# Running part of the input projection inside the token mixers of a two-layer decoder trunk

### What is the reference?

```python
for i in range(DEPTH):
    if i % 2 == 0:
        q, k, v, z, b, a, qm = jnp.split(x @ gdn_w_in, ...)      # 3072 + 16 + 512 columns
        mix = gated_deltanet(q, k, v, z, b, a, ...)              # z is used last: rms_norm(o) * silu(z)
    else:
        q, k, v, qm = jnp.split(x @ sb_w_in, ...)
        mix = stick_breaking(q, k, v)                            # v is used last: att @ v
    mem_o = memory_attention(qm, mem, mem_w_kv[i])               # km, vm = split(mem @ w_kv)
    y = jnp.concatenate([mix, mem_o], -1) @ w_out[i]
    x = layer_norm(ALPHA * x + y, ...)
    f = peer(x, ...)   # top-k of sub-key scores -> 32 experts; gelu(x . u[e]) * gate, summed over v[e]
    x = layer_norm(ALPHA * x + f, ...)
```

### What does the change do?

The first 8 groups of a unit's input projection (q, k and v of DeltaNet; q and k of stick-breaking) stay where they were. The other 6 (z and the memory queries of DeltaNet; v and the memory queries of stick-breaking), and for unit 0 also the four groups of the memory's keys and values, are cut into 32 pieces each, of one matmul of 128 rows by 256 columns, and the pieces are set between the steps of the mixer (and, in DeltaNet, of the memory attention): `fill` on TensorE, `evict` on ScalarE. They accumulate in two banks of `acc`. So `acc` isn't free for the expert sums of units 0 to 2, and there VectorE sums all 32 rows of a token without TensorE. As `XT` must now live through the mixer, the mixers' scratch moves to the half of `X` that belongs to the unit. Unit 0 and 1 load these rows from the input after the mixer; unit 2 and 3 first store them to a DRAM buffer and load them back after the mixer (2 MB each way). The last doubling step of the inverse in DeltaNet leaves out a product that nobody reads, the work between the projection groups moves to earlier groups, and the weights of the cost list change (DeltaNet's "P" and "TPU" 2.8 to 2.3; stick-breaking's "z", "later" and "sbo" 1.68 to 3.4 in unit 2 and 2.15 in unit 3; memory attention 1.67 to 1.5).

```diff
-    NPROJ = 14
+    NFIRST = 8
...
+    def heads_ahead(u):
+
+        return 2 if UNITS[u][1] else 3
+
+    FILLS, FILL, TARGETS = [], {}, []
+    HEAD_BEATS, MEMORY_BEATS = 15, 8
+    for u, (l, f) in enumerate(UNITS):
+        z, qm = [("z", u, i) for i in range(4)], [("qm", u, i) for i in range(2)]
+        kv = [("kv", 0, w) for w in range(NKV)] if u == 0 else []
+        v = [("v", u, i) for i in range(4)]
+        FILLS.append(z[:2] + kv + z[2:3] + qm + z[3:] if l % 2 == 0 else v + qm)
+        for name in FILLS[u]:
+            FILL[name] = len(FILL)
+        total = PIECES * len(FILLS[u])
+        if l % 2 == 0:
+            beats = HQ * HEAD_BEATS
+            early = [(total - PIECES) * (b + 1) // beats for b in range(beats)]
+            TARGETS.append(early + [total - PIECES + PIECES * (b + 1) // MEMORY_BEATS for b in range(MEMORY_BEATS)])
+        else:
+            TARGETS.append([PIECES] + [PIECES + (total - PIECES) * (b + 1) // (2 * H) for b in range(2 * H)])
+
+    def finished(u, beat):
+
+        before = TARGETS[u][beat - 1] // PIECES if beat else 0
+        return FILLS[u][before:TARGETS[u][beat] // PIECES]
...
-    ON_DVE = [8, 8, 8, 0]
+    ON_PE = [False, False, False, True]
     SLOT_COUNT = TU * SLOTS
-    DIAG_SLOTS = [n for n in range(len(UNITS) * SLOT_COUNT) if n % GROUP >= ON_DVE[n // SLOT_COUNT]]
+    DIAG_SLOTS = [n for n in range(len(UNITS) * SLOT_COUNT) if ON_PE[n // SLOT_COUNT]]
...
-        kbT, Kp, Vp, Lm = (half_bank(XT, i) for i in range(4))
+        own = [X[:, TU * f:TU * f + TU, :].rearrange("p t d -> p (t d)") for f in range(HALVES)]
+        kbT_of, Kp_of, Vp_of, Lm_of = ([half_bank(a, i) for a in own] for i in range(4))
...
+        spill = nc.dram_tensor("spill", (HALVES, P, TU, D), F32, kind="Internal").ap()
...
+            def own_rows(u):
+
+                f = UNITS[u][1]
+                src = spill[f] if UNITS[u][0] else xr[:, TU * f:TU * f + TU, :]
+                sp.dma_start(X[:, TU * f:TU * f + TU, :], src).then_inc(x_landed, 16)
+
+            def put_away(u):
+
+                f = UNITS[u][1]
+                was_read(sp, "norm_b", 1, u - HALVES, 3)
+                sp.dma_start(spill[f], X[:, TU * f:TU * f + TU, :]).then_inc(spilled, 16)
...
+                if name[0] == "proj" and name[2] == 1 and UNITS[name[1]][0]:
+                    put_away(name[1])
+                if name[0] == "out" and name[2] == 1:
+                    u = name[1]
+                    full(sp, *(("mo", u, MH - 1) if UNITS[u][0] == 0 else ("sbo", u, H - 1)))
+                    if UNITS[u][0]:
+                        sp.wait_ge(spilled, 16 * (UNITS[u][1] + 1))
+                    own_rows(u)
+                if name == ("out", 0, 2):
+                    sp.dma_start(X[:, TU:NT, :], xr[:, TU:NT, :]).then_inc(x_next_landed, 16)
...
+            def fill(u, beat):
+
+                for i in range(TARGETS[u][beat - 1] if beat else 0, TARGETS[u][beat]):
+                    name = FILLS[u][i // PIECES]
+                    half, k = divmod(i % PIECES, KT)
+                    g = FILL[name]
+                    w = W[:, LOADS[name] % 2, :].rearrange("p (k c) -> p k c", c=WCOLS)
+                    ps = sub(fill_bank(*name), 2)[:, half, :]
+                    if half == 0 and k == 0:
+                        weights(*name)
+                        if name[0] == "kv":
+                            pe.wait_ge(mem_landed, 16)
+                        if g >= 2:
+                            pe.wait_ge(fill_read[g % 2], g // 2)
+                    a = memT_of[0] if name[0] == "kv" else xT
+                    cols = slice(half * P, half * P + P)
+                    if name[0] == "v" or name[0] == "kv" and name[2] >= NKV // 2:
+                        last = pe.matmul(ps, a[:, k, cols], w[:, k, :], start=(k == 0), stop=(k == KT - 1))
+                    else:
+                        last = pe.matmul(ps, w[:, k, cols], a[:, k, :], start=(k == 0), stop=(k == KT - 1))
+                    if half == 1 and k == KT - 1:
+                        last.then_inc(fill_done, 1)
...
+                fill(u, beat + 2)
...
+                    fill(u, beat + 5 + 2 * n)
                     for h in range(2):
                         ps = sub(group("TPU", u, j, n, h))
                         was_read(pe, "P", u, j, n, h)
-                        for t in range(TU):
-                            pe.matmul(ps[:, t, :], TT[:, h, 1, t, :], sub(Pm)[:, 2 * h + t, :], start=True, stop=True)
+                        if n + 1 < len(LEVELS):
+                            for t in range(TU):
+                                pe.matmul(ps[:, t, :], TT[:, h, 1, t, :], sub(Pm)[:, 2 * h + t, :], start=True, stop=True)
                         for t in range(TU):
                             last = pe.matmul(ps[:, TU + t, :], sub(Pm)[:, 2 * h + t, :], TT[:, h, 1, t, :], start=True, stop=True)
                         done(last)
+                    fill(u, beat + 6 + 2 * n)
...
+                fill(u, 0)
                 later(0)
                 for h in range(H):
+                    fill(u, 1 + 2 * h)
                     if h + 1 < H:
                         later(h + 1)
+                    fill(u, 2 + 2 * h)
+                    fill_was_read(pe, "v", u, h // 2)
                     pe.wait_ge(att_exp, H * f + h + 1)
                     ps = group("sbo", u, h)
                     for s in range(2 * nb):
                         lo = P if s == 2 * nb - 1 else 0
-                        last = pe.matmul(ps[:, lo:T], sbv[:, s, h * P:h * P + P], sb_z[h % AHEAD][:, s, lo:T],
+                        last = pe.matmul(ps[:, lo:T], sbv[:, s, h * P:h * P + P], sb_z[f][h % ahead][:, s, lo:T],
                                          start=(s == 0), stop=(s == 2 * nb - 1))
                     done(last)
-                    if h + AHEAD < H:
...
-                n, i, D_ = u * SLOT_COUNT + k, k % GROUP, ON_DVE[u]
-                if i < D_ - 1:
+                if not ON_PE[u]:
                     return
-                if i == D_ - 1:
-
-                    pe.wait_ge(v_freed[(n - 1) % RING], (n - 1) // RING + 1)
-                    a = ident[:, :]
-                else:
-                    d = DIAG_SLOTS.index(n)
-                    pe.wait_ge(diag_made, d + 1)
-                    pe.wait_ge(v_landed[n % RING], 16 * (n // RING + 1))
-                    a = diag[:, d % DIAGS, :]
-                first = k % SLOTS == max(D_ - 1, 0)
-                if first and n >= SLOTS:
-                    pe.wait_ge(acc_read, n // SLOTS)
+                n = u * SLOT_COUNT + k
+                d = DIAG_SLOTS.index(n)
+                pe.wait_ge(diag_made, d + 1)
+                pe.wait_ge(v_landed[n % RING], 16 * (n // RING + 1))
+                a = diag[:, d % DIAGS, :]
+                first = k % SLOTS == 0
+                if first and d:
+                    pe.wait_ge(summed, d // SLOTS)
...
+            def evict(u, beat):
+
+                f = UNITS[u][1]
+                for name in finished(u, beat):
+                    what, i = name[0], name[2]
+                    func = ACT.Copy
+                    if what == "z":
+                        dst, func = zT[:, 2 * i:2 * i + 2, :], ACT.Silu
+                    elif what == "qm":
+                        dst = qmT[:, 2 * i:2 * i + 2, :]
+                    elif what == "v":
+                        dst = sbv[:, TU * f:TU * f + TU, WCOLS * i:WCOLS * i + WCOLS]
+                    elif i < NKV // 2:
+                        dst = KM[:, 2 * i:2 * i + 2, :]
+                    else:
+                        dst = VM[:, :, WCOLS * (i - NKV // 2):WCOLS * (i - NKV // 2) + WCOLS]
+                    act.wait_ge(fill_done, FILL[name] + 1)
+                    act.activation(dst, sub(fill_bank(*name), 2), func).then_inc(fill_read[FILL[name] % 2], 1)
...
+                dve.wait_ge(x_landed, 16 * (u + 1))
...
             def expert_value(u, k):
 
-                n, i = u * SLOT_COUNT + k, k % GROUP
-                if i >= ON_DVE[u]:
+                n, i = u * SLOT_COUNT + k, k % SLOTS
+                if ON_PE[u]:
                     return
                 dve.wait_ge(v_landed[n % RING], 16 * (n // RING + 1))
-                a, c = VR[:, n % RING, :], coef[:, (n // GROUP) % 2, i:i + 1]
+                a, c = VR[:, n % RING, :], coef[:, (n // GROUP) % 2, k % GROUP:k % GROUP + 1]
                 if i == 0:
...
             def expert_sum(u, t):
                 n = TU * u + t
                 m = SLOTS * (n + 1) - 1
-                dve.wait_ge(v_freed[m % RING], m // RING + 1)
                 dve.wait_ge(dot_made, SLOTS * (n + 1))
                 a = X[:, TU * UNITS[u][1] + t, :]
-                dve.scalar_tensor_tensor(out=a, in0=a, scalar=ALPHA, in1=acc[:, :, :].rearrange("p c n -> p (c n)"),
-                                         op0=ALU.mult, op1=ALU.add).then_inc(acc_read, 1)
-                dve.wait_ge(acc_read, n + 1)
```

(118 more changed lines are left out.)

151 lines of the change are left out of this document (96 added, 55 removed), and 2 rows, old and new, of the table SHARE.

### Where does the old version spend its time?

One profiled execution on the slowest core, in us unless ns is written; L12 is line 12 of the kernel. 1 busy time (PEld: TensorE's weight loads), 2 busy tenths in 40 slices (PEclk: granted clock), 3 DMA queues, 4 the chain that ended last, 5 costly groups with the idle time before them and its releaser, 6 DMA issues. The chain is left out here.

```text
span 3007.5 us, 26813 instructions
## 1 busy us (share of the span) xinstructions
PE 2498.7 (83%) x10692; PEld 1987.1 (66%) x10692; DVE 1670.5 (56%) x2458; ACT 514.3 (17%) x917; POOL 715.6 (24%) x554
## 2 busy tenths in 40 slices
PE   8999887999997777989996758699996698448687
PEld 7888776888886655868785536578874586313233
DVE  0221542117658886566456787527468877765453
ACT  0131222011411223010100241011015301010101
POOL 1000000000332221321234344201333443144441
PEclk9999877999997777979998868899997797779998
DMA  5433000424896655866599978825997798389996
GB/s 211 187 140 126 1 1 21 162 101 168 304 424 225 233 200 200 347 260 238 230 390 399 414 271 335 321 85 218 394 421 273 294 387 341 146 328 422 382 422 246
DMA packets 91723, 771.91 MB, mean 257 GB/s; under 512 B 10128, under 2 KB 10192, under 8 KB 10320
## 3 DMA queue, kind: packets, MB, share of 16 engines
q0 software_dynamic: 73728, 536.90, 45.4%
q1 hardware_dynamic: 17872, 233.29, 19.8%
HBM read 765.96 MB, written 4.19 MB: 256 GB/s over the span
## 5 line engine op out<-in xcount | busy, mean ns | idle before, releaser
L575 PE MATMUL banks<-XT,W 128*128 128x256 f32 x4096 | 898.7, 382 | 6.5 <-ACT XT L986 6.5
L575 PEld LDWEIGHTS banks<-XT,W 128*128 128x128 f32 x4096 | 785.5, 192 | 120.5 <-issue 15.3
L1605 DVE CUSTOM_DVE_ANT_0 UR<-UR,X 128x2048 f32<-128x2048 f32 x256 | 588.0, 2299 | 271.8 <-DMA UR<-in_peer_u,idx 264.4
L529 POOL DMA_INDIRECT VR<-in_peer_v,idx x256 | 362.6, 1417 | 1069.3 <-DVE VR L1629 807.9
L529 POOL DMA_INDIRECT UR<-in_peer_u,idx x256 | 341.7, 1335 | 1152.2 <-DVE gate L1595 832.9
L1629 DVE SCALAR_TENSOR_TENSOR VR<-VR,coef 128x2048 f32<-128x2048 f32 x168 | 394.7, 2350 | 108.8 <-DMA VR<-in_peer_v,idx 100.0
L916 PE MATMUL acc<-VR,diag 128*128 128x512 f32 x512 | 240.4, 618 | 137.3 <-issue 72.6
L583 PE MATMUL banks<-W,MIX 128*128 128x256 f32 x1536 | 340.2, 385 | 11.3 <-DVE MIX L1415 6.7
L583 PEld LDWEIGHTS banks<-W,MIX 128*128 128x128 f32 x1536 | 296.2, 193 | 56.3 <-issue 16.2
L916 PEld LDWEIGHTS acc<-VR,diag 128*128 128x128 f32 x512 | 95.9, 196 | 277.3 <-issue 227.6
L916 PE MATMUL acc<-VR,ident 128*128 128x512 f32 x192 | 112.8, 743 | 93.2 <-DVE VR L1629 81.4
(11 more groups left out here) (221 smaller groups left out, 2414.8 us busy)
## 6 DMA issues: line engine op xcount, KB each, us to landing
W<-in_gdn_chunks SPq DMA_DIRECT2D x28, 2048.0 KB, 8.2
W<-in_sb_chunks SPq DMA_DIRECT2D x28, 2048.0 KB, 11.4
W<-in_out_chunks SPq DMA_DIRECT2D x32, 1536.0 KB, 9.6
W<-in_query_chunks SPq DMA_DIRECT2D x16, 2048.0 KB, 8.5
W<-in_kv_chunks SPq DMA_DIRECT2D x8, 2048.0 KB, 8.8
R<-in_mem_turned SPq DMA_DIRECT2D x2, 2048.0 KB, 9.5
X<-in_x SPq DMA_DIRECT2D x1, 4096.0 KB, 18.2
UR<-in_peer_u,idx POOLq DMA_INDIRECT x256, 11.2
```

The lines of the kernel that those rows point to most:

```text
L529: pool.indirect_dma_start(ring[:, n % RING, :], None, rows, bass.IndirectOffsetOnAxis(idx[:, u % 2, t, s:s + 1], 0)).then_inc(landed[n % R ...
L575: last = pe.matmul(sub(ps, 2)[:, b, :], w[:, k, b * P:b * P + P], src[:, k, :], start=(k == 0), stop=(k == kt - 1))
L1605: dve.tensor_tensor_reduce(a, a, X[:, TU * UNITS[u][1] + k // SLOTS, :], 1.0, 0.0, ALU.mult, ALU.add, hdot[:, gi, k % GROUP:k % GROUP + 1] ...
```

### How long did it take before?

| | |
|---|---|
| time, median of 3 runs | 3011.41 us (3004.75 to 3011.87) |
| the profiled execution | 3009.95 us, span 3007.5 us |
| TensorE (PE) matmul busy | 2498.7 us, 83% |
| weight loads (PEld), overlapping PE | 1987.1 us, 66% |
| VectorE (DVE) busy | 1670.5 us, 56% |
| ScalarE (ACT) busy | 514.3 us, 17% |
| GpSimd (POOL) busy | 715.6 us, 24% |
| mean granted clock of TensorE | 0.887 of full |
| DMA traffic | 771.91 MB, mean 257 GB/s |

### Did it help?

Run time went down by 5.3%.

The changed kernel takes 2848.97 us (median of 4 runs, 2847.36 to 2852.61) against 3011.05 us before: ratio 0.9468, 95% interval 0.9451 to 0.9484. It is 162 us faster.

A forecast was written before the change was run, and what follows sets the result against it. TensorE was taken to bound the projections, while in the mixers it waits for VectorE. From 3011 us, 352 gross (unit gains of 65, 74, 74 and 59, identity work 80) came off and 120 went back: 2780 us, range 2680 to 2890.

The forecast's parts named there:

- Unit 0: Unit 0's projection and mixer: 140 us leave the projection, the mixer takes 75 us longer, a gain of 65 us.
- Unit 1: Unit 1's projection and mixer: 84 us leave the projection, the mixer grows by 10 us, a gain of 74 us.
- Units 2 and 3: Their projections and mixers: 84 us moved in each, mixers grow by 10 and 25 us, gains of 74 and 59 us.
- Identity matmuls: TensorE's 112.8 us of identity matmuls and 81.4 us waiting for value sums go; 80 us counted, those in mixers being slack.
- Given back: Gathers in less time, rows put away and fetched again, expert rows in a denser chain: 120 us charged.
- The last stretch: After unit 3's routing products: the prediction lists no separate gain or loss there.
- The way to the other side: All four mixers, VectorE-bound, stretch by the 392 us moved, gathers arrive late: 3050 us; chance of slower 0.06.

### Why was the prediction right in its direction and range, and missed the gain of layer 1?

The forecast was 2780 us, range 2680 to 2890: 352 us gained gross, 120 given back. The kernel came to 2849 us, in the range, 69 us above the likeliest case. The 120 us were one lump for all units, and what it had to cover lay mostly in layer 1; that the time fell in the range owes something to that lump and isn't a sign that each stage was read rightly.

**The main cause of the gain: the first layer's DeltaNet mixers had idle TensorE time, and the moved projection groups fill it.** The DeltaNet units gained 139 of the 162 us, 74 in unit 0 and 65 in unit 1. With the moved groups of these two mixers (all but the last of each) run as one block ahead of the mixer, all else as in the changed kernel, the time went from 2849.0 to 2960.0 us.

*Unit 0, forecast: 140 us off the projection, the mixer 75 us longer, 65 gained.* Right: the mixer grew by 60.7 us and the unit gained 74. No expert steps run beside it, and TensorE was left as the limit. The windows show it: 184 us busy in 226 at a granted clock of 0.80 before, 278 busy in 287 at 0.99 after. Part of the old mixer's length was the clock itself: it fell while TensorE paused for VectorE, and as it goes between two levels, 1.2 and 2.4 GHz, a mean of 0.80 means 40% of the stretch at the lower one (0.6 x 1 + 0.4 x 0.5 = 0.8). The mixer's 160 products of one line took 335 ns each then and 278 ns with the gaps filled. The Trainium skill, "TensorE: Matmul & The Clock Gate", section "What's actually happening", names these two levels and activity as what moves the clock between them; the trace agrees, as the clock was at 0.99 once the gaps were filled.

*Unit 1, forecast: the mixer grows by 10 us, 74 gained, and some identity work beside.* Nearly right: the mixer grew by 25 us and the unit gained 65. VectorE is busy for 263 of its 325 us and takes part of the room.

*Units 2 and 3, forecast: mixers grow by 10 and 25 us, 74 and 59 gained, and identity work beside.* This is the step that failed: it took the room in these mixers from TensorE's load alone, and VectorE and the gathers stood only in the lump of 120 us. The mixers grew by 112 and 54 us, and the units gained 12 and 30 us, 41 in all. The windows of 210 us for these mixers had taken in 88 and 61 us of other stages. The mixers themselves took 121.7 and 149.3 us. TensorE was idle for half of the first (busy 59 of 121 us) and a third of the second (95 of 149), but VectorE was busy for 101 of 121 and 128 of 149 us (83 and 86%), and the expert steps (a step is one dot product or one value row) that used to stand beside the long projection moved into them: 67 instead of 32 stand in unit 2's mixer, 57 instead of 40 in unit 3's. The projections shrank by more than the moved 84 us (129 and 90), since the identity matmuls and TensorE's waits for value sums left them too: with the sums on VectorE alone, and nothing moved, they had already come down from 240.7 to 213.7 and from 201.9 to 194.4 us. How VectorE fills unit 2's mixer, over five kernels ("waits" are its waits for gathered rows):

| kernel | steps in unit 2's mixer | mixer, us | VectorE busy + waits, us | share |
|---|---|---|---|---|
| before | 32 | 121.7 | 100 + 0 | 82% |
| before, sums on VectorE alone | 43 | 137.8 | 126 + 7 | 96% |
| changed, old weights of the cost list | 47 | 161.9 | 135 + 19 | 95% |
| changed, a quarter of every expert row | 61 | 190.1 | 168 + 10 | 94% |
| changed | 67 | 234.1 | 182 + 40 | 95% |

The first two kernels have no projection pieces in the mixer and the others have 84 us of them, yet in all but the first VectorE's work and its waits for rows account for 94 to 96% of the mixer. The pieces aren't free of any cost by this table: from the second row to the third four steps come in and the mixer grows by 24 us. **In layer 1's mixers the limit is the stream of expert steps, 2.3 us of VectorE each and a megabyte of gathered rows.** The rows' share in it is shown: fetching a quarter of each row made the change worth 222 us instead of 162. Moving steps back out of the mixers, with the old weights of the cost list, left the time at 2846 us. That the rest is VectorE's own time is argued from its busy time, 169 of 190 us in the mixer with quarter rows; no run made its steps cheaper.

*Identity matmuls, forecast: 80 us.* The term was too large: with the sums on VectorE alone the kernel before gained 36.6 us. Much of the 81.4 us that TensorE waited for value sums came back as waits for VectorE in another place: those for the softplus step of stick-breaking rose from 21.8 to 61.8 us in that run, since VectorE still does the same sums.

*Given back, forecast: 120 us for gathers and VectorE in a denser chain.* The mechanism was right and the term too small: 352 us gross against 162 measured leave 190 us. Of these some 43 are the identity term, counted at 80 and worth 36.6, and about 60 the gathers' pace; that the others are VectorE's time is argued, as said.

*The last stretch, forecast: unchanged.* It grew by 17.8 us. When the last unit's routing products end, VectorE still has 3 value rows of the unit before to add and waits for each of them, so the first gather of the last unit starts 38.7 us after their end (2453.3 against 2414.6) instead of 22.0 us (2616.6 against 2594.6).

*The way to the other side* was that the mixers' chains are bound by VectorE with expert steps in it, that pieces between the steps delay them, and that all four mixers stretch by as much as was moved. Its first half came true in layer 1: unit 2's mixer grew by 112 us for 84 moved. The delay by pieces did not: with the stick-breaking pieces run as one block ahead of the mixers the time rose to 2946.6 us. One thing wasn't tried by itself: storing the rows of `X` to DRAM and loading them again. DMA traffic grew by 10.5 MB in all (771.91 to 782.36 MB). In the trace the rows are back 29 us before unit 2's mixer ends (1644.8 against 1674.1 us) and 5 us before unit 3's does (2205.5 against 2210.4), so nobody waits for them; what these transfers cost the gathers beside them stays open.

### What carries over to other kernels?

Slack of one engine is worth what the busiest queue beside it leaves: before work is moved into an engine's gaps, look in exactly that stage at the engine that the gaps wait for, and at what that engine waits for. Here the same edit gained 74 us where no expert steps ran, 65 where they did but seldom waited for rows (42 of 713 us before), and 12 and 30 us where VectorE waited for rows for 101 of 651 and 86 of 554 us. VectorE's busy share of the old mixer alone wouldn't have told them apart: it was 80% in the unit that gained 65 us and 83 to 86% in the other two, at a DMA share of 0.59 against 0.77 to 0.78. The Trainium skill, "Perfetto Trace Analysis", section "Optimization Strategy", advises interleaving regimes whose most-contended engine differs; unit 0 (TensorE busy 278 of 287 us) bears it out, and in the stick-breaking units it gave little, as the expert stream ran beside projection and mixer alike. Cut the windows at the stage's own first and last instruction, and count what else stands in them: a mixer that "grew by 112 us" had taken in 35 more expert steps.

### What did the runs show of the hardware?

A stream of whole 8 KB rows can hold its reader back even with the DMA share below one: in the changed kernel VectorE waited 116 us for gathered rows in 573 us with a DMA share of 0.84 (336 GB/s), and with quarter rows the same waits came to 38 us in that window. The last stretch, with 64 to 67 steps in all four kernels, took 413 and 431 us with whole rows and 350 us with quarter rows in both. Windows of the changed kernel, unit 2's expert stretch and one hundred us of the last stretch:

```profile
1250.00:1823.00 573.00, 426.13 (x1833) 360.59 (x1832) 411.07 (x513) 98.20 (x154) 196.95 (x132) 0.85 0.84 336
...
2500.00:2600.00 100.00, 78.23 (x176) 32.94 (x176) 56.45 (x57) 9.02 (x25) 49.83 (x41) 0.95 1.01 422
```

With gathers alone the rate reaches 422 GB/s at a DMA share of 1.01. Gathers and projection weights together reached the same in the kernel before, for 75 us in unit 1's projection:

```profile
827.00:902.00 75.00, 75.00 (x350) 64.35 (x349) 43.62 (x40) 8.55 (x19) 24.37 (x19) 1.00 1.01 423
```
